# A 25th ring slot for streamed expert weights, and an fp32r scatter of the expert outputs

### What does this kernel compute?

```python
def hier_moe(x, wg, bg, we, be, w1, w3, w2):
    ...
    combine = jnp.einsum('nk,nke->ne', top_w, jax.nn.one_hot(expert_id, N_EXPERTS, dtype=jnp.float32)).astype(x.dtype)
    out = jnp.zeros_like(xt)
    for e in range(N_EXPERTS):
        h = jax.nn.silu(xt @ w1[e]) * (xt @ w3[e])
        out = out + combine[:, e:e + 1] * (h @ w2[e])
    return out.reshape(B, T, D)

def reference(...):
    ...
        h = h + hier_moe(rms_norm(h, norm2_g[l]), ...)
    return rms_norm(h, final_norm_g)
```

### What was edited?

The ring gets a 25th slot. It lies over tiles that only the router and the attention use (part of the constants, the router's weights, small statistics); some more of these move into slots that are loaded late, and the constants come in three transfers where they came in two. The slot is loaded when the number of passes is known. The next chunk goes to slot 0, those behind it to slots 2 to 23, so slots 1 and 24 are used once in a round of 48 chunks.

The scatter becomes two fp32r matmuls against a 0/1 matrix: ScalarE scales a piece by its row's weight (`share`) and rounds it to fp32r, VectorE makes the rest (`ylo`), and both are added. Piece 4 gets a PSUM bank of its own, and the pieces share three places in `gab`. In the last block the order of the pieces changes, VectorE takes the squares of one half row in ScalarE's place, and the two halves of the tokens get their reciprocal roots one after the other.

```diff
-SLOTS = 24
+SLOTS = 25
-SINGLES = 6
+SINGLES = 5
-AT = [*range(SLOTS), *range(SLOTS)]
+AT = [*range(SLOTS), 0, *range(2, SLOTS - 1)]
...
-        con = sb("con", [P, K_DIST])
+        con = sb("con", [P, K_TRI])
...
+        conr = router("conr", [P, K_DIST - K_TRI])
+        rw = router("rw", [P, KT, HD])
+        rb = router("rb", [P, RC])
+        sPT1 = router("sPT1", [P, 3 * P])
+        wg = router("wg", [P, 2, P])
+        pcnt = router("pcnt", [P, 8 + MAXPASS])
...
-            return bank[(0, 3)[p % 2]][rows, 0:PIECES[p][1] - PIECES[p][0]]
+            return bank[(0, 3, 0, 3, 1)[p]][rows, 0:PIECES[p][1] - PIECES[p][0]]
+        def place(p):
+            c = (0, 256, 0, 256, 384)[p]
+            return slice(c, c + PIECES[p][1] - PIECES[p][0])
+        SCATTERED = (3, 5, 6, 7, 7)
...
-            sp.dma_start(con[:, P:], consts[:, P:K_DIST]).then_inc(con_in, 16)
+            sp.dma_start(con[:, P:], consts[:, P:K_TRI]).then_inc(con_in, 16)
+            sp.dma_start(conr[:], consts[:, K_TRI:K_DIST]).then_inc(con_in, 16)
...
             early(SLOT_XHI, SLOT_ATT)
+            sp.wait_ge(passes_done, 1)
+            sp.dma_start(ring[:, SLOT_ROUTER], single(SLOT_ROUTER)).then_inc(router_slot_in, 16)
 
             for c in range(SLOTS, SLOTS + SINGLES):
...
             def second_copy(after, p):
                 act.wait_ge(ye_full, after * NP + (p + 1))
-                nc.scalar.copy(yN[:, columns(p)], second_out(p, slice(0, P))).then_inc(yn_done, 1)
+                act.wait_ge(comb_done, after * NP + SCATTERED[p])
+                nc.scalar.activation(yN[:, place(p)].bitcast(F32R), second_out(p, slice(0, P)), ACT.Copy, scale=share).then_inc(yn_done, 1)
...
             second_copy(blocks, 0)
             second_copy(blocks, 1)
+            second_copy(blocks, 2)
             last_square(0, 0)
-            last_square(0, 1)
-            second_copy(blocks, 2)
-            last_square(1, 0)
-            last_square(1, 1)
             second_copy(blocks, 3)
             second_copy(blocks, 4)
-            last_square(2, 0)
-            last_square(2, 1)
-            act.wait_ge(rstd_last, 1)
+            for n in (1, 2):
+                for t in range(NT):
+                    last_square(n, t)
+            act.wait_ge(rstd_last, 2)
...
                 nc.vector.tensor_copy(rslot, bank[1][:, T:T + 1])
-                nc.vector.tensor_copy(cmbT, bank[1][:, 0:T]).then_inc(cmb_done, 1)
+                nc.vector.tensor_scalar(cmbT.bitcast(F32R), bank[1][:, 0:T], 0.0, None, ALU.is_gt)
+                nc.vector.tensor_reduce(share, bank[1][:, 0:T], AX.X, ALU.add).then_inc(cmb_done, 1)
...
+                for p in range(NP):
+                    dve.wait_ge(yn_done, b * NP + (p + 1) + 1)
+                    dve.wait_ge(comb_done, b * NP + (NP + SCATTERED[p]))
+                    nc.vector.scalar_tensor_tensor(ylo[:, place(p)].bitcast(F32R), second_out(p, slice(0, P)), share, yN[:, place(p)],
+                                                   ALU.mult, ALU.subtract).then_inc(ylo_done, 1)
...
-            gain(1, slice(0, 512), bank[5][:], 3 * NT + NT)
-            gain(2, slice(512, 768), summed(1, 2), 3 * NT + 2 * NT)
+            half_row = last_squares[:, 1, 512:D]
+            step(nc.vector.tensor_copy(half_row, bank[5][:]))
+            step(nc.vector.scalar_tensor_tensor(last_squares[:, 1, 0:512], half_row, 1.0 / D, half_row, ALU.mult, ALU.mult,
+                                                accum_out=stat[:, 13:14]))
+            gain(1, slice(0, 512), half_row, 3 * NT)
+            gain(2, slice(512, 768), summed(1, 2), 3 * NT + 3)
...
+            for t in range(NT):
+                dve.wait_ge(ssq_done, 3 * NT + 4 + t)
+                nc.vector.tensor_tensor(stat[:, 28 + t:29 + t], stat[:, 28 + t:29 + t], stat[:, 16 + t:17 + t], ALU.add).then_inc(means_done, 1)
...
                         pe.wait_ge(yn_done, b * NP + (p + 1) + 1)
                         if p != NP - 2:
                             pe.sem_inc(expert_used, 1)
+                        pe.wait_ge(ylo_done, b * NP + (p + 1))
                         for t in range(NT):
-                            ins = mm(sum_of_piece(t, p), cmbT[:, t * P:(t + 1) * P], yN[:, columns(p)],
+                            onehot = cmbT[:, t * P:(t + 1) * P].bitcast(F32R)
+                            mm(sum_of_piece(t, p), onehot, yN[:, place(p)].bitcast(F32R), start=False, stop=False)
+                            ins = mm(sum_of_piece(t, p), onehot, ylo[:, place(p)].bitcast(F32R),
                                      start=False, stop=last and j == ROUND - 1 and (p == 1 or p in (2, NP - 1) and t == NT - 1))
                         ins.then_inc(comb_done, 1)
...
                     second(1)
                     combine(0)
+                    second(2)
+                    combine(1)
+                    second(3)
                     if j < ROUND - 1:
-                        second(2)
-                        combine(1)
-                        second(3)
                         combine(2)
+                        second(4)
                     else:
-                        combine(1)
-                        second(2)
+                        second(4)
                         combine(2)
-                        second(3)
-                    second(4)
                     combine(3)
                     combine(4)
```

More of the change, by code:

```diff
@@ L1 @@
+import math
 from contextlib import ExitStack
@@ L74 @@
 SLOT_XLO, SLOT_MERGED, SLOT_O, SLOT_XHI = 18, 19, 20, 21
-SLOT_ATT, SLOT_Q = 22, 23
-AT = [*range(SLOTS), *range(SLOTS)]
+SLOT_ATT, SLOT_Q, SLOT_ROUTER = 22, 23, 24
+AT = [*range(SLOTS), 0, *range(2, SLOTS - 1)]
 CHUNK_SET = {n: (SET_A, SET_B)[i % 2] for i, n in enumerate(SPLITS)}
@@ L112 @@
 K_ID = 0
-K_TRI = K_ID + P
+K_IOTA = K_ID + P
+K_TRI = K_IOTA + CAP
 K_ONE = K_TRI + P
-K_IOTA = K_ONE + P
-K_SL = K_IOTA + CAP
+K_SL = K_ONE + P
 K_RK = K_SL + HEADS
@@ L151, in build @@
         h = sb("h", [P, NT, D])
-        con = sb("con", [P, K_DIST])
+        con = sb("con", [P, K_TRI])
         prm = sb("prm", [P, PR_N])
         ring = sb("ring", [P, SLOTS, SLOT])
-        stat = sb("stat", [P, 64])
+        stat = sb("stat", [P, 44])
         part = {s: over(f"part{s}", [P, SLOT], "ring", s * SLOT) for s in range(SET_A, SET_B + 4)}
@@ L166, in build, with router @@
         kv = sb("kv", [P, 4 * T])
-        gts = sb("gts", [P, NT, GATES])
+        gts = over("gts", [P, NT, GATES], "ring", SLOT_Q * SLOT + REP * T + K_N - K_DIST)
+        in_router = [SLOT_ROUTER * SLOT]
+        def router(name, shape):
+            t = over(name, shape, "ring", in_router[0])
+            in_router[0] += math.prod(shape[1:])
+            return t
+        conr = router("conr", [P, K_DIST - K_TRI])
[4 more added lines that the diff above has]
+        pcnt = router("pcnt", [P, 8 + MAXPASS])
         hidT = sb("hidT", [P, 4, KVG, 32])
         cw2 = sb("cw2", [P, 4, HD])
-        kcT = sb("kcT", [P, 32])
+        kcT = over("kcT", [P, 32], "ring", SLOT_ATT * SLOT + 15 * P)
         vbd = sb("vbd", [P, KVG, REP * HD])
-        pcs = sb("pcs", [P, 4, NT * HEADS])
+        pcs = over("pcs", [P, 4, NT * HEADS], "ring", SLOT_ATT * SLOT + 15 * P + 32)
         att = over("att", [P, SLOT], "ring", SLOT_ATT * SLOT)
-        sPT1 = sb("sPT1", [P, 3 * P])
         qcur = sb("qcur", [P, T])
@@ L178, in build @@
         npass = sb("npass", [P, 2], I32)
[L179 to L182, removed]
+        smx = over("smx", [P, 2, NT], "ring", SLOT_ATT * SLOT + 15 * P + 96)
+        ssum = over("ssum", [P, 4, NT], "ring", SLOT_ATT * SLOT + 15 * P + 104)
+        coef = over("coef", [P, 4, NT], "ring", SLOT_ATT * SLOT + 15 * P + 112)
         otmp = sb("otmp", [P, KVG * NT * HD])
@@ L185, in build @@
         gab = sb("gab", [P, 2, 512])
-        wg = sb("wg", [P, 2, P])
         mixed = over("mixed", [P, 2, 2, T], "ring", SLOT_MIX * SLOT)
-        rw = sb("rw", [P, KT, HD])
-        rb = sb("rb", [P, RC])
         kT = kv[:, 0:2 * T].rearrange("p (b t) -> p b t", b=2)
@@ L230, in build @@
         mlo = over("mlo", [P, KT, T], "ring", SLOT_XLO * SLOT)
-        routed = over("routed", [P, 3, NT, NE], "wg")
-        comb, mask, rank = routed[:, 0], routed[:, 1], routed[:, 2]
+        routed = sb("routed", [P, 2, NT, NE])
+        comb, rank = routed[:, 0], routed[:, 1]
+        mask = over("mask", [P, NT, NE], "ring", in_router[0] - 8 - MAXPASS - 2 * P)[:]
         fin = over("fin", [P, NT, D], "ring", 12 * SLOT)
@@ L238, in build @@
         last_squares = over("last_squares", [P, NT, D], "ring", 14 * SLOT)
+        act_squares = over("act_squares", [P, NT, D], "ring", 15 * SLOT)
         xgT = kv[:].rearrange("p (k s) -> p k s", k=KT)
-        yN = gab[:].rearrange("p a c -> p (a c)")
+        yN, ylo = over("yN", [P, 2 * QC], "gab"), over("ylo", [P, 2 * QC], "gab", 2 * QC)
+        gflat = gab[:].rearrange("p a c -> p (a c)")
         h2T = [kv[:, 0:512], kv[:, 512:1024], ga, gb]
@@ L248, in build @@
```

(69 more changed lines are left out.)

### Where does the old version spend its time?

One profiled execution on the slowest core, in us unless ns is written; L12 is line 12 of the kernel. 1 busy time (PEld: TensorE's weight loads), 2 busy tenths in 40 slices (PEclk: granted clock), 3 DMA queues, 4 the chain that ended last, 5 costly groups with the idle time before them and its releaser, 6 DMA issues.

```text
span 414.6 us, 7327 instructions
## 1 busy us (share of the span) xinstructions
PE 388.9 (94%) x2990; PEld 269.0 (65%) x2990; DVE 176.9 (43%) x340; ACT 145.4 (35%) x285; POOL 12.8 (3%) x33
## 2 busy tenths in 40 slices
PE   7999999999999999999989999999989999979783
PEld 5999988767777777788865555545354646445342
DVE  3847674999898685784263010010102010100203
ACT  6834442638565635442221122121221212211033
POOL 3001000300000000000010000000000000000000
PEclk9999999999999999999999999999999999999897
DMA  8999999643441597569997999999999999999972
GB/s 297 420 417 345 390 397 363 261 152 108 147 154 62 192 344 269 191 243 403 427 419 251 418 430 430 428 411 428 427 427 427 428 428 430 427 428 424 425 326 103
DMA packets 17310, 139.88 MB, mean 337 GB/s; under 512 B 2176, under 2 KB 2560, under 8 KB 5632
## 3 DMA queue, kind: packets, MB, share of 16 engines
q1 hardware_dynamic: 16416, 138.60, 83.0%
q10 hardware_dynamic: 864, 0.84, 0.6%
HBM read 138.38 MB, written 1.05 MB: 336 GB/s over the span
## 4 chain that ended last, share of the span: by engine, by line
PE 47%; issue 46%; DVE 5%; POOL 1%; ACT 0%; POOLq 0%; DVEq 0%
PE bank L1545 5%; PE bank L1547 4%; PE bank L1546 4%; PE bank L1403 4%; PE bank L1404 4%; PE bank L1405 4%; PE bank L1668 2%; PE bank L1666 2%; PE bank L1667 2%; PE bank L1507 1%; PE bank L1533 1%; PE bank L1519 1%; PE bank L1388 1%; PE bank L1565 1%; PE bank L1465 1%
## 5 line engine op out<-in xcount | busy, mean ns | idle before, releaser
L1781 PE MATMUL bank<-ring,kv 128*32 128x512 f32 x512 | 64.1, 607 | 6.9 <-DMA ring<-in_experts 3.9
L464 DVE TENSOR_TENSOR part<-ring,part 128x2048 fp32r<-128x2048 f32 (+1 forms) x26 | 57.4, 2213 | 18.7 <-ACT part L457 18.7
L457 ACT CAST part<-ring 128x2048 fp32r<-128x2048 f32 (+1 forms) x26 | 48.0, 1847 | 31.2 <-DMA ring<-in_front 31.1
L1321 DVE TENSOR_TENSOR kv<-bank,prm 128x512 f32<-128x512 f32 x8 | 5.5, 692 | 109.4 <-PE bank L1749 109.4
L1749 PEld LDWEIGHTS bank<-qcur,h 128*128 128x128 f32 x256 | 32.3, 194 | 28.4 <-issue 28.4
L1749 PE MATMUL bank<-qcur,h 128*128 128x128 f32 x256 | 39.8, 293 | 0.0
L1545 PE MATMUL bank<-part,xhi 128*128 128x512 f32 x96 | 39.2, 408 | 0.0
L1821 PE MATMUL bank<-ring,hidT 128*32 128x256 f32 (+1 forms) x640 | 35.2, 342 | 3.2 <-DMA ring<-in_experts 2.7
L1831 PE MATMUL bank<-gab,vbd 128*128 128x256 f32 (+1 forms) x160 | 36.3, 359 | 1.4 <-ACT gab L911 1.3
L1547 PE MATMUL bank<-part,xlo 128*128 128x512 f32 x96 | 37.6, 391 | 0.0
L1546 PE MATMUL bank<-part,xhi 128*128 128x512 f32 x96 | 37.5, 390 | 0.0
(11 more groups left out here) (243 smaller groups left out, 532.6 us busy)
## 6 DMA issues: line engine op xcount, KB each, us to landing
ring<-in_experts SPq DMA_DIRECT2D x31, 2048.0 KB, 30.9
ring<-in_experts SPq DMA_DIRECT2D x32, 1024.0 KB, 8.4
ring<-in_front SPq DMA_DIRECT2D x28, 1024.0 KB, 5.7
ring<-in_front SPq DMA_DIRECT2D x4, 512.0 KB, 6.9
ring<-in_projs SPq DMA_DIRECT2D x4, 512.0 KB, 5.1
ring<-in_experts SPq DMA_DIRECT2D x4, 512.0 KB, 31.1
ring<-in_front SPq DMA_DIRECT2D x2, 560.0 KB, 8.9
h<-in_x SPq DMA_DIRECT2D x2, 512.0 KB, 3.8
```

The lines of the kernel that those rows point to most:

```text
L457: nc.scalar.copy(high(n, half)[:, 0:c].bitcast(F32R), raw(n, half)[:, 0:c]).then_inc(hi_done, 1)
L464: nc.vector.tensor_tensor(low(n, half)[:, 0:c].bitcast(F32R), raw(n, half)[:, 0:c], high(n, half)[:, 0:c], ALU.subtract).then_inc(split_do ...
L1781: ins = mm(bank[0][CAP * e:CAP * (e + 1)], xgT[:, q, CAP * e:CAP * (e + 1)], expert(j, q, e), start=(q == 0), stop=(q == NQ1 - 1))
```

### How fast was the old version?

| | |
|---|---|
| time, median of 3 runs | 417.2 us (416.52 to 417.85) |
| profiled execution, its own time | 416.37 us |
| profiled execution, span | 414.6 us |
| TensorE matmul busy | 388.9 us (94%) |
| TensorE weight load busy | 269.0 us (65%) |
| VectorE busy | 176.9 us (43%) |
| ScalarE busy | 145.4 us (35%) |
| DMA | 139.88 MB, mean 337 GB/s |
| scatter matmuls (L1831) | 36.3 us in 160 records |

### Faster or slower?

Change in run time: -0.24%.

| | before | after |
|---|---|---|
| median of 12 runs each, same chips | 416.71 us (415.89 to 417.85) | 415.85 us (415.12 to 416.70) |
| ratio, 95% interval | | 0.9976 (0.9966 to 0.9986) |
| profiled execution: its time, its span | 416.37 us, 414.6 us | 415.54 us, 413.7 us |

The kernel became faster by 0.24%, about 1.0 us, where 3.1 us were forecast: the direction held, the size was a third.

What follows compares the result with a forecast made beforehand. The weight stream was taken to bound the expert stage, so its restart after the early fill and the work behind its last bytes counted. Slot 1.1 plus end 2.0 made 3.1 us less: 414.1 us, range 411.6 to 416.9 us.

Steps and rivals of the forecast that it cites:

- What bounds the expert stage: Expert stage: the weight stream at 425 GB/s bounds it, with every DMA engine busy, while TensorE could go faster.
- The faster scatter inside the stage: Scatter in mid-stage: faster matmuls there buy nothing; they pay only at the end.
- The slot: Stream at 218 to 223 us: 1 MB (2.45 us) issued into a 3.7 us hole; 1.1 us won after a pause.
- the pause: Stream after the refill: slot 1 no longer returns, so the second chunk waits for slot 2 until 224.65 us, about 1.3 us.
- the carrying: From the early fill to the end: the 1.1 us left of 2.45 us counts in full as time won.
- The end: Last block from 398.48 us on: about 2.7 us saved, 0.7 us added by VectorE's low part, net 2.0 us.
- the faster pieces: Last block's scatter: a 256-column piece takes about 0.45 us as four fp32r matmuls, against 1.13 us as four float32 records.
- that low part: VectorE's low part in the last block: adds about 0.7 us behind the last piece.
- the move of squares to VectorE: Last block: with faster pieces and the new order, part of about 2.7 us saved from 398.48 us on.
- The rival, a lower clock in the last block: TensorE's tail after 398.48 us stretches by half, about 4.5 us, to 418.6 us; slower had chance 0.10.

Runs made afterwards that it cites:

- run 24: Not a run's label: "run 24 slots" means using a 24-slot ring, as in the kernel before (416.71 us), the scatter alone (415.71 us) and the new layout alone (416.81 us).

### Why was the prediction right in direction and wrong in size?

**The main cause.** The gain of 0.24% comes from the fp32r scatter with its new order of pieces and the new last norm, and it is made behind the last wait for the weights: from the start of the last second product to the first store the kernel took 10.7 us where it took 11.6. With the fp32r scatter and the new last norm alone the kernel took 415.71 us, a ratio of 0.9980 (0.9969 to 0.9991) to before; with the 25th slot alone it took 416.88 us, a ratio of 1.0005 (0.9994 to 1.0016). Together they gave 0.9976 (0.9966 to 0.9986).

**What bounds the expert stage: right.** The stream of weights sets the time up to the last block. The last block's second product waited for its weights in every trace (0.63 us in the kernel before, 0.69 us after), and where the stream ran earlier, that product started earlier: with slot 1 put back into the order of reuse it started at 396.69 us in place of 398.21, and the kernel took 414.25 us in place of 415.85. The faster scatter inside the stage bought nothing: with the scatter alone the last second product began at 398.59 us, against 398.48 us before. TensorE's busy time, 22.44 of 23 us in mid-stage, doesn't by itself show that TensorE had room; the scatter alone does, as it took that busy time from 131.3 to 126.6 us between 240 and 380 us while the stream stayed at 427 GB/s.

**The slot, forecast as 1.1 us less: measured as none.** The prediction saw that slot 1 no longer comes back, so that the second chunk to follow waits for slot 2, took 1.3 us for the pause that this makes, and carried the rest of the 2.45 us to the end. The pause was of that size: at 224 to 227 us the stream moved 210 GB/s with the slot alone, where the kernel before moved 401, and 191 GB/s missing over 3 us are 573 KB, 1.35 us at 425 GB/s. The lead behind it was there too: from 218 to 227 us the slot alone moved 2.70 MB and the kernel before 2.18 MB, 0.52 MB more or 1.2 us at 425 GB/s. The step that failed is the carrying, a loss between 227 us and the end that the prediction put at nothing without a reason. In the three traces with slot 1 idle the last second product began at 398.21, 398.52 and 397.56 us, a mean of 398.10; in the three that run 24 slots (the kernel before, the scatter alone, the new layout alone) at 398.48, 398.59 and 398.64 us, a mean of 398.57. Only 0.5 us of lead was left there, and none in the time that these runs resolve (at most 0.06% with the slot alone). From 240 to 380 us the five traces with a loaded 25th slot moved 425.0 to 425.4 GB/s, the two of the old layout 426.7 and 426.9, and the new layout alone 425.7; 1.5 GB/s over 140 us are 0.5 us, which is about what the lead lost. Whether the layout, the new order of transfers or chance lowers the rate stays open.

More is lost behind the first store. From there to the end of the span the three kernels that load no 25th slot took 4.5 us, and the five that load it 4.8 to 5.2 us, in one trace each. In each of these five an 8 KB transfer of instructions falls between the last stores, and in none of the three. That it holds up the last store is likely and not shown: no run moves it.

What the idle slot costs is shown by using it. With slots 0 to 22 reused in turn, the slot for the second reuse comes back one product earlier, and the stream moved 385 GB/s at 224 to 227 us without the scatter and 399 GB/s with it. With scatter and norm as before the 25th slot then took 415.52 us, a ratio of 0.9973 (0.9960 to 0.9987), against 416.88 us and 1.0005 with slot 1 idle: 1.36 us, the size of the pause. So the pause was priced rightly. But even with no pause only part of the 2.45 us that 1 MB takes arrived: the last second product started at 396.66 us, 1.9 us ahead of the 24-slot traces, the first store went out at 408.24 us, 1.8 us ahead of the kernel before, and the time was 1.1 us less. A loss of about 1.3 us between the stream and the end is what the forecast lacked; with the pause on top of it nothing was left.

A chunk that is issued when little is left in the queue starts late: the one issued at 224.60 us in the changed kernel landed 5.0 us later, where its bytes take 2.45 us at 425 GB/s, and the stream was slow up to about 227 us. The Trainium skill (DMA: Bandwidth & Descriptors, Anatomy of one DMA) gives about 2.0 us of fixed cost beside the time of the bytes, for transfers issued from GpSimd. These are issued from SyncE, and the trace agrees in kind, with about 2.5 us.

**The end, forecast as 2.0 us less: measured as 0.9 us to the first store.** From the start of the last second product to the first store the kernel before took 11.58 us, the changed one 10.69 us, and the one with the scatter alone 10.70 us. Two terms were mis-sized.

First, the faster pieces. The prediction set a 256-column piece's whole duration before, 1.13 us, against four times a spacing after, 0.45 us, so 0.68 us less for each. The spacing is nearly as read: behind a first gap of 0.22 us the fp32r matmuls of a piece start 0.11 to 0.12 us apart. But the last one's own 0.28 us comes on top, and a piece took 0.73 us (400.56 to 401.29). The three of them took 2.20 us where they took 3.09 (1.99 and 1.10), 0.9 us less and not 2.0. From the start of the last second product to the last scatter matmul TensorE saved 1.39 us in all (8.91 to 7.52 us). How much of that is the number format and how much the new order wasn't separated: the third piece stood 0.71 us behind ScalarE's copy before, and no such wait shows after. The 128-column pieces gained next to nothing: eight float32 records took 1.16 us, and eight fp32r matmuls take 1.07 us, since they also start 0.11 us apart with half the columns. The timeline of the changed kernel (`yN` is the rounded half, `ylo` the rest):

```profile
403.89 0.38 PE L1886 MATMUL bank<-yN,cmbT 128*128 128x256 f32 x1
...
404.35 0.28 PE L1887 MATMUL bank<-ylo,cmbT 128*128 128x256 f32 x1
...
404.79 0.28 PE L1887 MATMUL bank<-ylo,cmbT 128*128 128x128 f32 x1
404.85 0.19 PEld L1886 LDWEIGHTS bank<-yN,cmbT 128*128 128x128 f32 x1
404.90 0.27 PE L1886 MATMUL bank<-yN,cmbT 128*128 128x128 f32 x1
404.96 0.19 PEld L1887 LDWEIGHTS bank<-ylo,cmbT 128*128 128x128 f32 x1
405.01 0.28 PE L1887 MATMUL bank<-ylo,cmbT 128*128 128x128 f32 x1
```

Each of them loads its own 128-column weights, and the loads too start 0.11 us apart, which points to them as what sets the pace; no run here isolates it. The Trainium skill (TensorE: Matmul & The Clock Gate, LDWEIGHTS) puts a load at its columns divided by 1.2 in ns, 107 ns for 128 columns; the spacing here agrees, though the record of a load is 0.19 us long. Besides, the first piece waited 0.41 us for VectorE's low part. The prediction had charged 0.7 us for that low part behind the last piece, where no wait shows.

Second, from the last scatter matmul to the first store 2.67 us grew to 3.17, where the prediction had booked the move of squares to VectorE as part of a saving. Moving squares to VectorE put its copy and squares (0.69 us each) and the delayed gain (0.69 and 0.42 us) ahead of the means in VectorE's queue: ScalarE's last sum of squares was ready at 406.61 us, and the first instruction of the means came at 407.12 us. Before, VectorE had only the last sum to add, 0.04 us after ScalarE's last square. With the old last norm put back into the changed kernel the first store went out 0.42 us sooner after the last second product, but the time was 415.72 us, a ratio to before of 0.9977 (0.9967 to 0.9986), which doesn't differ from the changed kernel's; its stores took 5.2 us to the end of the span in place of 4.8. So this half of the loss is seen in the trace and not shown in the time.

**The rival, a lower clock in the last block: didn't come.** The 32 matmuls of the last second product took 1.93 us before and after. The granted clock of the changed kernel was 0.68 on average between 360 and 370 us, so part of that stretch went at 1.2 in place of 2.4 GHz; TensorE had been busy for 7.51 of the 10 us before. It fell again between 405 and 410 us (0.73), where the last scatter matmul ends at 405.73 us. In the stretch from 370 to 405 us the changed kernel had 1.00, where the kernel before had 0.68 from 390 to 395 us.

### What carries over to other kernels?

One more slot in a ring pays in full only if every slot keeps its turn: a slot that drops out of the order makes the next transfer wait for a later one, and here that wait cost 1.36 us (416.88 us, against 415.52 us with the slot put back). A lead of the stream is not yet time won: even with every slot in turn 1.1 us of 2.45 arrived, so follow the lead to the last wait for the stream and on to the last store. In a stage bound by a stream, price a faster matmul only from the last wait for the stream to the end, and there engine by engine in queue order, since work moved to an idle engine stands in line ahead of that engine's last step. Before pricing a faster number format, look at the spacing of the matmuls of the width in question, and set spacing against spacing and duration against duration: a stream of loads, one for each matmul, may set it in place of the columns.

### What was not expected of the hardware?

The fp32r matmuls of the scatter start 0.11 us apart at 256 and at 128 columns alike, so halving the columns saved nothing. A transfer issued to a nearly drained queue left the stream slow for about 2.4 us (issue at 224.60 us, 246 GB/s over 224 to 227 us), almost as long as the 1 MB that it moves takes at 425 GB/s. The stores at the end took 0.3 to 0.7 us longer in the five traces in which an 8 KB transfer of instructions falls between them (4.8 to 5.2 us from the first store to the end of the span, against 4.5 us in the three others); whether it is the cause stays open.
